# Hybrid decoder layer on eight cores: a ring of 20 weight tiles, shared buffers, and norms whose gains and biases come by TensorE

## The chip, the cores and the metric

The kernel runs on the 8 cores of one Trainium2 chip, each core with its own program copy and its own inputs. The metric is the device time of the slowest core in microseconds (us). Before the change the median of three runs is 377.05 us (376.05 to 377.17).

## The reference

One layer over 512 tokens and 16 meta tokens with 1024 channels; shapes and the branches are shortened here.

```python
h = layer_norm(concat([meta, x]), ln_in_g, ln_in_b)            # 528 rows of 1024
proj = h @ w_in[l]                                             # xr | gate_r | xp | g_logits
y_a = rglru_branch(xr, gate_r, ...) @ w_proj_a[l]              # conv, gates, scan h_t = a_t h_(t-1) + b_t, * gelu(gate)
y_b = pool_branch(xp, pool_w[l], pool_scale[l]) @ w_proj_b[l]  # trailing means over 2/4/8/16 rows
gates = sigmoid(g_logits)
merged = gates[..., :D] * y_a + gates[..., D:] * y_b
h = layer_norm(ALPHA * h + merged @ w_out[l], ln1_g[l], ln1_b[l])
# peer_retrieve: per token and head (8 heads), two score lists of 128 keys
q = h @ w_q[l]; s = q . sub_keys
sv, si = top_k(s, 16); comb = sv[0][:, None] + sv[1][None, :]
cv, ci = top_k(comb, 16); ids = k1 * 128 + k2; wts = softmax(cv)
# peer_experts: 128 experts per token, rows gathered from expert_u and expert_v
z = gelu(h . expert_u[ids]); ffn = sum_e wts[e] * z[e] * expert_v[ids[e]]
out = layer_norm(ALPHA * h + ffn, ln2_g[l], ln2_b[l])[:, 16:]
```

## The kernel before

Each core owns 64 of the 512 tokens. It also computes the recurrence (convolution, gates, scan over 528 rows) for all tokens up to its own, padded at the front so that every core has the same 528 rows. Everything else is done for its own 64 rows. A [64 x 1024] row block is laid out as [128 x 512]: partitions 0 to 63 hold the left half of the channels, 64 to 127 the right half (`halves`).

The program is written per engine, with semaphores by hand, so program order on each engine is the order of work.

**Dense stage (to about 130 us).** SP issues the weight tiles of 512 KB in the fixed order `STREAM` into `ring`, a ring of `RING` = 16 tiles. A tile goes into the place of the tile `RING` before it, so `stream` first waits until that one was used (`used`, or `rnn_split` for tiles of the recurrence, which are split into a high and a low part). The order ends with 4 tiles of wpb, 8 of wpa and 16 of the query weights wq. The recurrence products are made in three passes (L408 to L410: high x high, low x high, high x low). VectorE and ScalarE do the convolution, the gates and the scan; `yat` takes the result. The pool branch uses `pooled`, `xp`, `poolt`, `poolw` and `mixt`.

**Middle (about 130 to 180 us).** The two branches, weighted by tanh gates (`tha`, `thb`), are merged, transposed into `mgt` (one half by ScalarE, one by VectorE) and multiplied by `wo`, on top of alpha times the input row (`O_BANK`). `half_norm` (L1116 to L1140) normalises: per-partition statistics, the pair of partitions of a token averaged by a product with `pair` (L606), deviation by ScalarE, then gain and bias from `lnh`, which holds the norm vectors copied to all 128 partitions by two broadcast transfers (L373). The result `h1` is transposed into `h1t` and multiplied by the query weights (L623) in three pieces `PIECES` of 1, 1 and 2 rounds; each piece is transposed and multiplied by the keys (L637). POOL copies `h1` into `h1dup` by four transfers (L381). `retrieve(rd)` on VectorE finds the top 16 of a round, `decode` turns them into `idx`.

**Expert stage (to the end).** A round has 16 slots; there are 4 rounds, 64 slots. For slot j POOL gathers one row of 2048 values (u and v of one expert) for each of 128 partitions into `uv[:, j % 8]` (L392), 8 buffers. It waits for `idx_ready` and for the release of the buffer (`v_used`). VectorE forms the dot product with `h1dup` (`hidden`, L1250), ScalarE applies GELU (L885), VectorE makes the diagonal (`diagonal`, L1257), TensorE multiplies it with v (L415, [64 x 512] twice). Retrievals 1 to 3 stand in VectorE's order before slots 6, 22 and 38, and take it some 11 us each. ScalarE's exponential of round 0 stands behind its work for all three query pieces; `weigh(0)` on VectorE waits for it ahead of slot 0. The last slot is gathered in two halves, u then v. A second `half_norm` and two stores end the program.

```python
            for j in range(SLOTS):
                if j in RETRIEVE_AT:
                    retrieve(RETRIEVE_AT[j])
                    weigh(RETRIEVE_AT[j])
                hidden(j)

                if 0 < j < SLOTS - 1:
                    diagonal(j - 1)
```

## Time and profile before

| | |
|---|---|
| median of 3 runs | 377.05 us |
| profiled execution, its own time | 377.56 us |
| its span (slowest core, 7) | 375.8 us |
| spans of the other cores | 366.7 to 370.4 us |
| TensorE busy | 268.0 us (71%) |
| VectorE busy | 242.8 us (65%) |
| ScalarE busy | 112.8 us (30%) |
| moved by DMA | 112.75 MB, mean 300 GB/s |
| of it the software queue (POOL) | 73.93 MB |
| of it the hardware queue (SP) | 38.45 MB |

The profile is of one execution. Times in it are us from the core's first instruction; the time of the execution is 1.76 us longer than the span of its slowest core. The page is that of core 7; other cores were asked as well. DMA share is the busy share of a core's 16 DMA engines, and GB/s what they moved. A TensorE matmul of float32 shows as two records. The granted clock (PEclk) is a share of TensorE's full speed.

### The profile page before, as it was taken

To read this page: it belongs to the slowest core of one execution; us is meant where nothing else is said; L and a number is where in the kernel's file an instruction comes from. 1 tells how busy PE (TensorE), PEld (TensorE's weight loads), DVE (VectorE), ACT (ScalarE), POOL (GpSimd) and SP (SyncE) were. 2 spreads that over 40 slices of the span, in tenths; PEclk is the share of its full clock that TensorE was granted. 3 is DMA by queue.
4 is the path that set the end of the run, shared out by engine and by line. 5 is a ranking of instruction groups with operands and counts; after the bars stand their busy time and mean duration, and the time that the engine had idled before them with its cause. 6 is when DMAs were issued, how large, how long until landed. Compare 5 with 4: busy or idle time off the path is not lost.

```text
span 375.8 us, 4062 instructions; the slowest of 8 cores (366.7 to 375.8 us)
## 1 busy us (share of the span) xinstructions
PE 268.0 (71%) x1387; PEld 138.7 (37%) x1387; DVE 242.8 (65%) x605; ACT 112.8 (30%) x243; POOL 85.8 (23%) x84
## 2 busy tenths in 40 slices
PE   3789999999999998844835466445666176666872
PEld 3467898995985446401301000011000010010330
DVE  4989989474999913810699644796447975444464
ACT  2829448459689311100412000121002100000001
POOL 0000000000041002430062734317444064443200
PEclk9889999999999999975585955558555585555598
DMA  7999999927999999999679999999999999999971
GB/s 199 325 329 319 321 330 334 312 110 228 271 268 309 228 241 359 355 317 344 217 222 304 331 334 344 337 344 344 337 342 341 319 337 343 330 352 339 329 329 28
DMA packets 22453, 112.75 MB, mean 300 GB/s; under 512 B 2960, under 2 KB 3216, under 8 KB 14112
## 3 DMA queue, kind: packets, MB, share of 16 engines
q0 software_dynamic: 11008, 73.93, 59.3%
q1 hardware_dynamic: 11136, 38.45, 32.5%
q8 instruction: 11, 0.18, 0.2%
q10 hardware_dynamic: 288, 0.11, 0.1%
q14 instruction: 10, 0.08, 0.1%
HBM read 111.70 MB, written 0.26 MB: 298 GB/s over the span
## 4 chain that ended last, share of the span: by engine, by line
DMA 41%; PE 31%; DVE 14%; issue 6%; SPq 4%; ACT 3%; DVEq 0%; ACTq 0%
DMA uv<-uv_d,idx 28%; PE ps L415 10%; DMA ring<-wq_d 9%; PE ps L408 6%; PE ps L410 6%; PE ps L409 6%; DMA ring<-wgr_d 4%; SPq L340 3%; DVE junk L1250 2%; DVE M L1053 1%; PE ps L540 1%; DVE diag L1257 1%; DVE X L1051 1%; ACT M L765 1%; DVE eq L1159 1%
## 5 line engine op out<-in xcount | busy, mean ns | idle before, releaser
L415 PE MATMUL ps<-uv,diag 128*64 128x512 f32 x256 | 101.6, 906 | 77.2 <-DVE diag L1257 77.1
L1250 DVE CUSTOM_DVE_ANT_0 junk<-h1dup,uv 128x1024 f32<-128x1024 f32 x64 | 78.4, 1225 | 63.2 <-DMA uv<-uv_d,idx 62.6
L392 POOL DMA_INDIRECT uv<-uv_d,idx x63 | 75.0, 1191 | 125.7 <-PE ps L415 112.1
L415 PEld LDWEIGHTS ps<-uv,diag 128*64 128x64 f32 x256 | 18.1, 182 | 157.3 <-DVE diag L1257 153.9
L885 ACT ACTIVATE gz<-z 128x1 f32<-128x1 f32 x64 | 13.0, 203 | 145.0 <-DVE z L1250 145.0
L408 PE MATMUL ps<-ht_hi,whi 128*128 128x256 f32 (+1 forms) x128 | 37.8, 295 | 0.0
L410 PE MATMUL ps<-ht_hi,wlo 128*128 128x256 f32 (+1 forms) x128 | 37.1, 290 | 0.0
L409 PE MATMUL ps<-ht_lo,whi 128*128 128x256 f32 (+1 forms) x128 | 37.0, 289 | 0.0
L369 POOL DMA_DIRECT2D wo<-wo_d x8 | 4.4, 581 | 102.6 <-PE ps L410 102.6
L408 PEld LDWEIGHTS ps<-ht_hi,whi 128*128 128x128 f32 x128 | 24.8, 194 | 3.3 <-issue 2.4
L415 PE MATMUL ps<-ring,ht 128*64 128x512 f32 x96 | 23.4, 617 | 2.6 <-DMA ring<-wgr_d 2.6
L623 PE MATMUL ps<-ring,h1t 128*64 128x256 f32 (+1 forms) x96 | 17.9, 514 | 10.2 <-DMA ring<-wq_d 5.8
L409 PEld LDWEIGHTS ps<-ht_lo,whi 128*128 128x128 f32 x128 | 24.8, 194 | 0.0
L410 PEld LDWEIGHTS ps<-ht_hi,wlo 128*128 128x128 f32 x128 | 24.8, 194 | 0.0
L1257 DVE TENSOR_SCALAR diag<-sel,gz,wts 128x64 f32<-128x64 f32 x64 | 19.9, 310 | 0.3 <-ACT gz L885 0.3
L1017 DVE SCALAR_TENSOR_TENSOR X<-xrp,par,X 128x528 f32<-128x528 f32 x24 | 18.5, 769 | 0.8
L408 PE MATMUL ps<-xc_hi,whi 128*128 128x256 f32 (+1 forms) x64 | 18.5, 289 | 0.5 <-ACT RT L750 0.5
L410 PE MATMUL ps<-xc_hi,wlo 128*128 128x256 f32 (+1 forms) x64 | 18.2, 284 | 0.0
L409 PE MATMUL ps<-xc_lo,whi 128*128 128x256 f32 (+1 forms) x64 | 18.2, 284 | 0.0
L461 PE MATMUL ps<-ident 128*128 128x128 f32 x83 | 13.5, 320 | 3.0 <-DMA ident<-ident_d 3.0
L916 DVE TENSOR_TENSOR wlo<-ring,whi 128x1024 fp32r<-128x1024 f32 x12 | 14.6, 1219 | 0.8 <-ACT whi L680 0.8
L461 PEld LDWEIGHTS ps<-ident 128*128 128x128 f32 x83 | 11.3, 166 | 8.9 <-issue 5.9
(178 smaller groups left out, 361.6 us busy)
## 6 DMA issues: line engine op xcount, KB each, us to landing
ring<-wgl_d SPq DMA_DIRECT2D x16, 512.0 KB, 18.0
ring<-wq_d SPq DMA_DIRECT2D x16, 512.0 KB, 23.7
ring<-wrnn_d SPq DMA_DIRECT2D x12, 512.0 KB, 16.1
ring<-wgr_d SPq DMA_DIRECT2D x8, 512.0 KB, 17.7
ring<-wpa_d SPq DMA_DIRECT2D x8, 512.0 KB, 7.7
wo<-wo_d POOLq DMA_DIRECT2D x8, 512.0 KB, 10.4
ring<-wxp_d SPq DMA_DIRECT2D x4, 512.0 KB
ring<-wpb_d SPq DMA_DIRECT2D x4, 512.0 KB, 4.3
```

The lines of the kernel that those rows point to most:

```text
L392: G.indirect_dma_start(uv[:, j % BUFS, :], None, uv_d, bass.IndirectOffsetOnAxis(ap=idx[:, j:j + 1], axis=0))\
L408: mm(out, lhi, rhi, start=start, stop=False)
L409: mm(out, lhi, rlo, start=False, stop=False)
L410: return mm(out, llo, rhi, start=False, stop=stop)
L415: last = mm(ps[half * OWN:(half + 1) * OWN, bank, :], stationary, tile[:, half * HD:(half + 1) * HD], start=start, stop=stop)
L461: nc.tensor.transpose(ps[:, bank, 0:P], ident[:, :], ident[:, :])
L623: last = mm(ps[half * OWN:(half + 1) * OWN, Q_BANK[n], 0:width], h1_rows(k), ring[:, ring_slot(name), col:col + width], start=k == 0, stop ...
L885: S_.activation(gz[:, j:j + 1], z[:, j:j + 1], ACT.Gelu_apprx_tanh).then_inc(gz_ready, 1)
L916: V.tensor_tensor(wlo[:, m % 2, :], ring[:, ring_slot(("rnn", m)), :], whi[:, m % 2, :].bitcast(F32), ALU.subtract).then_inc(rnn_split, 1)
L1017: ins = V.scalar_tensor_tensor(y, x[:, k:k + SEQ], w[k], y, ALU.mult, ALU.add)
L1250: V.tensor_tensor_reduce(junk[:, :], h1dup[:, :], uv[:, j % BUFS, 0:D], 1.0, 0.0, ALU.mult, ALU.add, z[:, j:j + 1]).then_inc(z_ready, 1)
L1257: V.tensor_scalar(diag[:, j % 2, :], sel2[:, :], gz[:, j:j + 1], wts[:, j:j + 1], ALU.mult, ALU.mult)\
```

## The change

- The ring has 20 tiles. To make room, `xp` and `mixt` share the buffer of `poolt`; `yat`, `tha`, `thb` and `poolw` lie in chunks of `X` that are no longer used; `h1` and `htown` lie in other dead areas. So `poolw` is loaded later, after the last row transposes, and a few waits are added for the overlaps (tanh after the third recurrence output, convolution 7 after the pool product).
- The norm vectors are loaded as one row per half (`ln_rows`, 8 KB each) instead of 128; TensorE spreads a row with a column of ones (`norm_rows`). For the first norm the transposed gains and biases are also made (`ln1_cols`), so that `xn`, the row without gain and bias, is transposed and the gain and bias are applied to the transposed pieces, in eight pieces of 64 columns. `h1` follows behind.
- `h1dup` is made by two products with `pair` between the first and second query piece and two copies of ScalarE (scale 2), not by transfers.
- The output product takes the chunks in `OUT_ORDER`, ScalarE's half of `mgt` first.
- The statistics of input tile 1 are made by ScalarE.
- In `retrieve` the pair sums stand behind the index of slot 0.
- The value product is made in four pieces of 256 columns over two banks, and the last two slots are gathered as u, u, v, v halves. The last norm takes its first half's statistics before the second half is done.
- Fewer warm-up matmuls stand in the middle (`WARM`).

```diff
-RING = 16
+RING = 20
...
-WARM = (16, 8, 16, 3, 8)
+WARM = (16, 1, 4, 8)
+
+SPLIT_SLOTS = 2
+
+OUT_ORDER = (0, 1, 4, 5, 2, 3, 6, 7)
...
+    yat = place("yat", [P, C, OWN], F32, in_chunk(0))
+    tha = place("tha", [P, HD], F32, in_chunk(1))
+    thb = place("thb", [P, HD], F32, in_chunk(2))
+    poolw = place("poolw", [P, POOL_GROUPS, P], F32, in_chunk(C - 1))
+    ln1_rows = place("ln1_rows", [P, P], F32, [at_a + 3 * SEQ * 4])
+    squares = place("squares", [P, D], F32, [r[0]])
...
-            sp.dma_start(poolw[:, :, :], poolw_d).then_inc(pool_in, 16)
             for constant, source_d in ((pair, pair_d), (sel2, sel_d), (iota, iota_d)):
                 sp.dma_start(constant[:, :], source_d).then_inc(const_in, 16)
-            stream(STREAM[POS[("xp", 0)]:])
-            sp.wait_ge(out_ready, 2)
+            for half in range(2):
+                sp.dma_start(ln1_rows[half * C:(half + 1) * C, :], ln_d[half, 0:D].rearrange("(c d) -> c d", d=P))\
+                    .then_inc(ln1_in, 16)
+            stream(STREAM[POS[("xp", 0)]:POS[("rnn", 5)]])
+            sp.wait_ge(tr_done, 2 * NT)
+            sp.dma_start(poolw[:, :, :], poolw_d).then_inc(pool_in, 16)
+            stream(STREAM[POS[("rnn", 5)]:])
+            sp.wait_ge(out_ready, 1)
...
-                G.dma_start(lnh[half * OWN:(half + 1) * OWN, :, :, :].rearrange("p n k d -> p (n k d)"),
-                            ln_d[half:half + 1, :].partition_broadcast(OWN)).then_inc(lnh_in, 16)
+                G.dma_start(ln_rows[half * OWN:half * OWN + 1, :, :, :].rearrange("p n k d -> p (n k d)"),
+                            ln_d[half:half + 1, :]).then_inc(ln_in, 16)
 
             G.dma_start(keys[:, :, :], keys_d).then_inc(keys_in, 16)
-
-            pool.wait_ge(h1_ready, 2)
-            for copy in range(2):
-                for half in range(2):
-                    G.dma_start(h1dup[copy * OWN:(copy + 1) * OWN, half * HD:(half + 1) * HD],
-                                h1[half * OWN:(half + 1) * OWN, :]).then_inc(h1dup_in, 16)
 
             for j in range(SLOTS):
...
-                if j < SLOTS - 1:
+                if j < SLOTS - SPLIT_SLOTS:
                     G.indirect_dma_start(uv[:, j % BUFS, :], None, uv_d,
                                          bass.IndirectOffsetOnAxis(ap=idx[:, j:j + 1], axis=0))\
                         .then_inc(uv_in[j % BUFS], 16)
-                else:
-
-                    rows = uv_d.rearrange("e (h d) -> (e h) d", h=2)
-                    for half, arrived in enumerate((uv_in[j % BUFS], last_v_in)):
-                        G.indirect_dma_start(uv[:, j % BUFS, half * D:(half + 1) * D], None, rows,
-                                             bass.IndirectOffsetOnAxis(ap=last_idx[:, half:half + 1], axis=0))\
-                            .then_inc(arrived, 16)
+            rows = uv_d.rearrange("e (h d) -> (e h) d", h=2)
+            for half in range(2):
+                for i in range(SPLIT_SLOTS):
+                    slot = (SLOTS - SPLIT_SLOTS + i) % BUFS
+                    G.indirect_dma_start(uv[:, slot, half * D:(half + 1) * D], None, rows,
+                                         bass.IndirectOffsetOnAxis(ap=last_idx[:, half, i:i + 1], axis=0))\
+                        .then_inc(last_v_in[i] if half else uv_in[slot], 16)
...
+            pe.wait_ge(ln1_in, 32)
+            nc.tensor.transpose(ps[:, COLS_BANK, 0:2 * C], ln1_rows[0:2 * C, :], ident[0:2 * C, 0:2 * C]).then_inc(cols_done, 1)
...
-            pe.wait_ge(mgt_dve, 1)
             pe.wait_ge(wo_in, 16 * C)
             merged_rows = chunk_of(mgt)
-            for k in range(C):
-                last = halves(O_BANK, merged_rows(k), wo[:, k, :], False, k == C - 1)
+            for k in OUT_ORDER:
+                if k == 2:
+                    pe.wait_ge(mgt_dve, 1)
+                last = halves(O_BANK, merged_rows(k), wo[:, k, :], False, k == OUT_ORDER[-1])
             last.then_inc(o_done, 1)
+
+            def norm_rows(n, i):
+
+                for half in range(2):
+                    at = half * OWN
+                    last = mm(ps[at:at + OWN, LN_BANK[n][i], :], ones[at:at + 1, :], ln_rows[at:at + 1, n, i, :],
+                              start=True, stop=True)
+                last.then_inc(spread, 1)
+
+            pe.wait_ge(ln_in, 32)
+            pe.wait_ge(ones_ready, 1)
+            norm_rows(0, 0)
             keep_warm(WARM[1], S_BANK[0])
-
             pe.wait_ge(const_in, 48)
             pe.wait_ge(pst_ready, 1)
             mm(ps[:, PST_BANK[0], 0:2], pair[:, :], nstat[:, 0, 0:2], start=True, stop=True).then_inc(pst_done, 1)
+            norm_rows(0, 1)
             keep_warm(WARM[2], S_BANK[0])
-            square_transposes(H1T_BANK, h1, h1t_done, ready=h1_ready)
-            keep_warm(WARM[3], S_BANK[0])
-            pe.wait_ge(h1t_act, 1)
-            pe.wait_ge(h1t_dve, 1)
+            square_transposes(H1T_BANK, xn, h1t_done, ready=xn_ready)
...
+                    if n == 0:
+                        copy = k % 2 + 2 * (k // (C // 2)) + 1
+                        pe.wait_ge(h1t_dve if k % 4 // 2 else h1t_act, copy)
...
+                    pe.wait_ge(h1_ready, 1)
+                    for half in range(2):
+                        own = slice(half * OWN, (half + 1) * OWN)
+                        mm(ps[:, DUP_BANK[half], :], pair[own, :], h1[own, :], start=True, stop=True).then_inc(h1dup_done, 1)
+
+            for part, bank in enumerate(F_BANK):
+                mm(ps[:, bank, 0:QUARTERS], alpha_ident[:, :], h1[:, part * QUARTERS:(part + 1) * QUARTERS],
+                   start=True, stop=False)
+            norm_rows(1, 0)
+            norm_rows(1, 1)
...
+                for part, bank in enumerate(F_BANK):
+                    for half in range(2):
+                        at = D + half * HD + part * QUARTERS
+                        last = mm(ps[half * OWN:(half + 1) * OWN, bank, 0:QUARTERS], diag[:, j % 2, :],
+                                  uv[:, j % BUFS, at:at + QUARTERS], start=False, stop=j == SLOTS - 1)
+                    if part == 0 and j == SLOTS - 1:
+                        last.then_inc(first_done, 1)
+                last.then_inc(v_used, 1)
...
+                        act.wait_ge(h1dup_done, half + 1)
+                        S_.activation(h1dup[:, half * HD:(half + 1) * HD], ps[:, DUP_BANK[half], :], ACT.Copy, scale=2.0)\
+                            .then_inc(h1dup_ready, 1)
...
+            act.wait_ge(h1_ready, 1)
+            act.wait_ge(spread, 3)
+            S_.activation(gain[:, :], ps[:, LN_BANK[1][0], :], ACT.Copy).then_inc(gain_ready, 1)
...
-            def half_norm(n, row, bank, ready):
+            def whole_stats(n):
 
                 st = nstat[:, n, :]
-                ch.done(V.bn_stats(stats[:, n, 0:6], ps[:, bank, :]))
-                ch.wait()
-                V.bn_aggr(st[:, 0:2], stats[:, n, 0:6]).then_inc(pst_ready, 1)
+                ch.wait()
...
+            ch.done(V.bn_stats(stats[:, 0, 0:6], ps[:, O_BANK, :]))
+            whole_stats(0)
+            inverse_deviation(0)
+            for half in range(2):
+                cols = slice(half * QUARTERS, (half + 1) * QUARTERS)
+                V.tensor_scalar(xn[:, cols], ps[:, O_BANK, cols], nstat[:, 0, 2:3], nstat[:, 0, 8:9],
+                                ALU.subtract, ALU.mult).then_inc(xn_ready, 1)
+            dve.wait_ge(cols_ready, 1)
             dve.wait_ge(h1t_done, 2)
-            V.tensor_copy(h1t[:, QUARTERS:], ps[:, H1T_BANK[1], 0:QUARTERS]).then_inc(h1t_dve, 1)
+            for k in (2, 3, 6, 7):
+                at = k % 4 * P + k // 4 * OWN
+                V.tensor_scalar(h1t[:, at:at + OWN], ps[:, H1T_BANK[1], at - QUARTERS:at - QUARTERS + OWN],
+                                ln1_column(0, k), ln1_column(1, k), ALU.mult, ALU.add).then_inc(h1t_dve, 1)
+            dve.wait_ge(spread, 2)
+            dve.wait_ge(xn_ready, 2)
+            ch.done(V.tensor_tensor(h1[:, :], xn[:, :], ps[:, LN_BANK[0][0], :], ALU.mult))
+            ch.wait()
+            V.tensor_tensor(h1[:, :], h1[:, :], ps[:, LN_BANK[0][1], :], ALU.add).then_inc(h1_ready, 1)
...
+            dve.wait_ge(first_done, 1)
+            ch.done(V.bn_stats(stats[:, 1, 0:6], ps[:, F_BANK[0], 0:QUARTERS]))
             dve.wait_ge(v_used, SLOTS)
-            half_norm(1, final[:, :], F_BANK, out_ready)
+            ch.done(V.bn_stats(stats[:, 1, 6:12], ps[:, F_BANK[1], 0:QUARTERS]))
+            whole_stats(1)
+            dve.wait_ge(gain_ready, 1)
+            dve.wait_ge(spread, 4)
+            ch.wait()
+            for part, bank in enumerate(F_BANK):
+                cols = slice(part * QUARTERS, (part + 1) * QUARTERS)
+                ch.done(V.scalar_tensor_tensor(final[:, cols], ps[:, bank, 0:QUARTERS], nstat[:, 1, 2:3],
+                                               gain[:, cols], ALU.subtract, ALU.mult))
+            inverse_deviation(1)
+            V.scalar_tensor_tensor(final[:, :], final[:, :], nstat[:, 1, 8:9], ps[:, LN_BANK[1][1], :],
+                                   ALU.mult, ALU.add).then_inc(out_ready, 1)
```

On TensorE, from the output product to the second query piece, before (`pair` products L606, warm-up L461, transposes L455, queries L623):

```order
L461 MATMUL ps<-ident 128x128 x8
L606 MATMUL ps<-nstat,pair 128x2 [waits pst_ready,const_in]
L461 MATMUL ps<-ident 128x128 x16
L455 MATMUL ps<-ident,h_64 128x128 [waits h1_ready]
L455 MATMUL ps<-ident,h_64 128x128
L455 MATMUL ps<-ident,h_64 128x128 [waits h1_ready]
L455 MATMUL ps<-ident,h_64 128x128
L461 MATMUL ps<-ident 128x128 x3
L623 MATMUL ps<-ring,h1t 64x256 [waits ring_in4,h1t_dve,h1t_act]
```

and with the change:

```order
L632 MATMUL ps<-ln_rows,ones 64x512 [waits ones_ready,ln_in]
L632 MATMUL ps<-ln_rows,ones 64x512
L482 MATMUL ps<-ident 128x128
L642 MATMUL ps<-nstat,pair 128x2 [waits pst_ready,const_in]
L632 MATMUL ps<-ln_rows,ones 64x512 x2
L482 MATMUL ps<-ident 128x128 x4
L476 MATMUL ps<-ident,xn 128x128 [waits xn_ready]
L476 MATMUL ps<-ident,xn 128x128
L476 MATMUL ps<-ident,xn 128x128 [waits xn_ready]
L476 MATMUL ps<-ident,xn 128x128
L660 MATMUL ps<-ring,h1t 64x256 [waits ring_in12,h1t_act]
```

Norm rows take the place of warm-up matmuls, the transposes read `xn`, and the first query product waits for one piece of ScalarE alone.

On SP, after the three small constants, before:

```order
L353 DMA poolw<-poolw_d 128x512
L355 DMA pair<-pair_d 128x128
L355 DMA sel_53<-sel_d 128x64
L355 DMA iota<-iota_d 128x16
L340 DMA ring<-wxp_d 128x1024 [waits used] x2
L340 DMA ring<-wxp_d 128x1024 [waits rnn_split]
L340 DMA ring<-wxp_d 128x1024 [waits used]
```

and with the change:

```order
L376 DMA iota<-iota_d 128x16
L378 DMA ln_rows<-ln_d 8x128 x2
L362 DMA ring<-wxp_d 128x1024 x4
L362 DMA ring<-wgl_d 128x1024 [waits used] x2
L382 DMA poolw<-poolw_d 128x512 [waits tr_done]
L362 DMA ring<-wrnn_d 128x1024 [waits rnn_split]
```

The four wxp tiles wait for nothing now, and `poolw` stands behind them and behind a wait for the row transposes.

## Rows read from the trace of the kernel before

**Rows 1.** Spans of the cores (us from first to last instruction).
```profile
core 0: 369.8 us, clock 0.781
...
core 7: 375.8 us, clock 0.773
```

**Rows 2.** Stretches: length, busy PE, PEld, DVE, ACT, POOL, PEclk, DMA share, GB/s; three of core 0, then 6, 7.
```profile
75.00:88.00 13.00, 13.00 (x105) 12.08 (x105) 10.11 (x14) 7.55 (x15) 0.00 (x0) 1.00 0.44 151
...
180.00:190.00 10.00, 1.48 (x6) 0.20 (x4) 8.76 (x42) 1.75 (x4) 1.88 (x2) 0.71 0.99 341
190.00:360.00 170.00, 99.97 (x266) 21.55 (x268) 103.32 (x276) 18.36 (x64) 62.26 (x52) 0.60 0.99 336
...
180.00:190.00 10.00, 1.70 (x8) 0.28 (x4) 9.24 (x48) 2.84 (x4) 3.43 (x4) 0.84 0.99 383
...
180.00:190.00 10.00, 8.91 (x34) 3.20 (x34) 8.36 (x18) 3.65 (x8) 2.01 (x2) 0.60 0.41 151
```

**Rows 3.** Timeline of core 0: start, us, engine, line, operation, out<-in, count.
```profile
153.23 3.62 PE L623 MATMUL ps<-ring,h1t 128*64 128x256 f32 x32
...
155.62 1.00 POOL L392 DMA_INDIRECT uv<-uv_d,idx  x1 [6.63 <-DVE idx L1209]
...
158.73 7.23 PE L623 MATMUL ps<-ring,h1t 128*64 128x512 f32 x32
...
170.18 1.22 DVE L1250 CUSTOM_DVE_ANT_0 junk<-h1dup,uv 128x1024 f32<-128x1024 f32 x1
...
180.73 1.23 DVE L1250 CUSTOM_DVE_ANT_0 junk<-h1dup,uv 128x1024 f32<-128x1024 f32 x1 [1.46 <-DMA uv<-uv_d,idx]
...
195.97 1.02 POOL L392 DMA_INDIRECT uv<-uv_d,idx  x1 [11.42 <-PE ps L415]
```

**Rows 4.** DMA queues of core 0 in 150:160, then in 160:170: packets, MB, share.
```profile
q1 hardware_dynamic: 717, 2.60, 77.5%
...
q1 hardware_dynamic: 46, 0.15, 4.4%
```

**Rows 5.** Timeline of POOL on core 7, gathers 0 and 8.
```profile
153.71 1.00 POOL L392 DMA_INDIRECT uv<-uv_d,idx  x1 [6.64 <-DVE idx L1209]
...
187.72 1.89 POOL L392 DMA_INDIRECT uv<-uv_d,idx  x1 [23.86 <-PE ps L415]
```

**Rows 6.** Timeline of TensorE on core 7.
```profile
30.94 0.72 PE L444 MATMUL ps<-ident,htok 80*128 80x80 f32 x8
...
175.41 1.98 PE L623 MATMUL ps<-ring,h1t 128*64 128x512 f32 x4 [2.92 <-DMA ring<-wq_d]
...
322.75 1.98 PE L415 MATMUL ps<-uv,diag 128*64 128x512 f32 x4 [1.42 <-DVE diag L1257]
```

**Rows 7.** Timeline of SP's queue on core 0.
```profile
78.90 10.79 SPq L340 DMA_DIRECT2D ring<-wpb_d  x4
```

**Rows 8.** DMA queues of core 7 in 120:135.
```profile
DMA packets 806, 3.51 MB, mean 234 GB/s; under 512 B 97, under 2 KB 97, under 8 KB 661
```

**Rows 9.** Timeline of core 0 from the output product to the queries.
```profile
142.85 0.70 DVE L1119 BATCH_NORM_STATS2 stats<-ps 128x6 f32<-128x512 f32 x1 [7.23 <-PE ps L415]
...
145.74 0.88 DVE L1139 SCALAR_TENSOR_TENSOR h<-h,nstat,lnh 128x256 f32<-128x256 f32 x2
...
147.68 3.67 PE L623 MATMUL ps<-ring,h1t 128*64 128x256 f32 x32 [0.23 <-issue]
```

**Rows 10.** Timeline of VectorE on core 0 at the end.
```profile
358.04 1.23 DVE L1250 CUSTOM_DVE_ANT_0 junk<-h1dup,uv 128x1024 f32<-128x1024 f32 x1 [1.48 <-DMA uv<-uv_d,idx]
...
359.77 1.22 DVE L1250 CUSTOM_DVE_ANT_0 junk<-h1dup,uv 128x1024 f32<-128x1024 f32 x1
...
362.76 0.70 DVE L1119 BATCH_NORM_STATS2 stats<-ps 128x6 f32<-128x512 f32 x1 [1.18 <-PE ps L415]
```

**Rows 11.** DMA queues of core 7 in 165:180.
```profile
q1 hardware_dynamic: 51, 0.17, 3.9%
```

**Rows 12.** Groups of instructions on the page of core 7: busy us, mean ns | idle before.
```profile
L415 PEld LDWEIGHTS ps<-uv,diag 128*64 128x64 f32 x256 | 18.1, 182 | 157.3 <-DVE diag L1257 153.9 <-issue 3.3
```

156 lines of the change are left out of this document (92 added, 64 removed).

## The prediction

> **What bounds the kernel now.** I read the spans first. Core 7 sets the time: 375.8 us, while core 0 needs 369.8 [rows 1]. So there are two questions: what bounds every core, and what core 7 loses on top.
>
> Next the view by stretches of time. From 190 to 360 us core 0 moves 336 GB/s with its DMA engines 0.99 busy, while TensorE is busy for 100 and VectorE for 103 of 170 us [rows 2]. That is the expert stage: 64 slots, each a gather of 128 rows of 8 KB, 1.0486 MB, so 1.0486 / 0.337 = 3.11 us a slot. The stage is a stream of transfers, and its end is the start of that stream plus 64 x 3.11 = 199 us plus a tail. Everything that shortens the path to the first gather counts in full, and so does every byte that other transfers put into the stream once it runs.
>
> Then the timeline of a usual core [rows 3]. Core 0 issues gather 0 at 155.62. Its query weights are there in time (32 records without a gap from 158.73), it works on slot 0 at 170.18, and slot 5 arrives only at 180.73: the transfers bound it. Query weights still use the queues after gather 0 is issued: 2.60 MB of them in 150 to 160 us and 0.15 MB in 160 to 170 [rows 4].
>
> Core 7 is different. It issues gather 0 earlier, at 153.71, but gather 8 only at 187.72 [rows 5], because its last query tile is multiplied at 175.41 after a wait for the transfer [rows 6]. ScalarE's exponential for the softmax weights stands behind the third query piece in program order, and VectorE does not start slot 0 without it. With all eight buffers full its transfers run dry: 151 GB/s in 180 to 190 us, while core 6 then moves 383 [rows 2].
>
> The earlier stage has a hole too. In 75 to 88 us core 0 moves only 151 GB/s [rows 2], because SP issues four wpb tiles over 10.79 us from 78.90 [rows 7]: it waits for ring tiles to be released. And in 120 to 135 us core 7's queues are full, yet move 234 GB/s [rows 8]; the broadcast of the norm vectors (two transfers of 64 rows of 8 KB from one row) is in that stretch.
>
> **The change, part by part.**
> (1) Ring of 20. Every weight tile is issued against the release four tiles earlier, so 4 x 0.524 = 2.1 MB move into the hole at 75 to 88 us, 6.2 us of transfer at 337 GB/s. TensorE is busy throughout that hole and gains nothing by itself. SP now also waits for the last row transposes before poolw; those end at 31.7 us [rows 6], when SP is still issuing tiles into full queues, so this costs nothing; were it later, the tiles already queued would cover it.
> (2) The norm vectors come as two rows (16 KB, not 1.05 MB) and h1dup is made by TensorE and ScalarE, not by 0.5 MB of transfers: 1.57 MB, 4.7 us at 337 GB/s, somewhat more at the rate of [rows 8]. With (1) the last query weights land some 11 us sooner, before gather 0 on core 0, where they were about done at 161. What this gives is only the part that stood in the gathers' way: of the 2.60 MB, three tenths fall after 157 us, with 0.15 MB later 0.93 MB, 2.8 us at most, nothing at least. I take 2.2, nearer the upper end, since those bytes shared the queues with gathers for certain.
> (3) The chain to gather 0. The output product starts on ScalarE's half of mgt without waiting for VectorE's, 0.45 us. From the statistics at 142.85 to the first query matmul at 147.68 there are 4.83 us [rows 9]. Now normalising waits for no gain: the copy of the statistics is gone, the full pass ahead of the reciprocal is gone, and the two passes of 0.44 become two of 0.42 with gain and bias applied in the eight column pieces after the transposes. I count 3.8 us, a gain of 1.0. Slot 0's index is computed ahead of the pair sums: 0.3. Against it 0.25 us for a small transpose and a copy of sixteen columns in the dense stage. TensorE's four norm row products fill places of removed warm-up matmuls. Sum 1.5; bounds 0 and 2.2.
> (4) Between the query pieces TensorE makes h1dup, two products of 512 columns, 1.1 us; ScalarE evacuates it twice for 0.6. That eats the head start of (3), so slot 0 is worked on at about 169.6 instead of 170.18, plus a gain copy ahead of the first GELU, which waits for a norm product: about 1 us on ScalarE. The cover is the stream: slot 5 is late by DMA, not by VectorE. Without that cover it would cost 1 to 3 us (rival C).
> (5) The value product in four pieces of 256 columns. 32 records of 256 columns took 3.62 us and 32 of 512 took 7.23 [rows 3]: time goes by columns, so nothing. At the lower of its clocks a slot takes 1.98 us [rows 6] out of 3.11.
> (6) The tail. The last two slots come as u halves, then v halves, so both dot products are done before the last bytes. On core 0 slot 62 starts at 358.04, slot 63 at 359.77, statistics at 362.76 [rows 10]: 4.7 us after slot 62 was complete, with VectorE in the way. Now only the last product follows the last landing, and half of the statistics is done ahead: 0.8 us less. Bounds 0 and 1.5. The final norm has about as much work as before.
> (7) The first norm's square sums on ScalarE: TensorE then waits for a gate tile anyway (first stage bound by transfers), so nothing; bounds 0.3 either way.
>
> **Sum.** Core 0: 1.5 + 2.2 + 0.8 = 4.5 us, span 365.3. Core 7 starts its stream two microseconds before core 0, and its dry stretch goes with the late tile, so it falls to some 365 and no longer decides. With a spread between cores of a few tenths the slowest is 365.6, and with the 1.76 us that lie outside the span (377.56 to 375.8) **367.3 us**. The profiled execution is 0.5 us above the median of the runs, 377.05, so this is 9.7 us, 2.6% below that median. Less than 0.3%, 1.1 us, could not be told from no change.
>
> That core 6 gains what core 7 leaves [rows 2] says that neighbours share bandwidth. The Trainium skill (HBM Reference, Specifications (TRN2)) says that two cores of a domain share it, with about 358 GB/s for each when both stream. The trace agrees on the sharing, but shows 336, not 358; by the page's figure a slot would be an estimated 2.93 us, 64 slots 11.5 us less and the time near 356.
>
> **Rivals.**
> A (0.60): as above, 365 to 369.
> B (0.10): the stream is faster than I take it, since no core now runs dry and restarts. 383 GB/s on core 6 [rows 2] shows that more is possible, but beside an idle neighbour; core 0, with its neighbours fed, shows 341 and 336. At 345 a slot is 3.04 us, 64 x 0.07 = 4.5 us less: 362.8. The page's figure would be the far end of this.
> C (0.12): a new wait takes over. Slot 0 waits for norm products and the gain copy, retrieval 1 starts late on VectorE, gather 13 is issued late. The 13 slots before it last 13 x 3.11 = 40.4 us from about 155.8, to 196.2, and before it went out at 195.97 [rows 3], 25.8 us after slot 0. If slot 0 gains nothing and the retrieval no time either, gather 13 goes out there and its data need some 2 to 3 us more: 2 to 3 us run dry, 370. Against it: slots 3 to 5 now wait less for transfers, which should bring retrieval 1 forward by 2 us.
> D (0.14): core 7's late tile stays. Its last 51 weight packets, 0.17 MB, came in 165 to 180 us [rows 11], long after the bulk, and I do not know that gathers did it. For it: core 7's weights were issued about when core 0's were. Then only (3), (6) and part of (2) remain on it: 373. The Trainium skill (DMA: Bandwidth & Descriptors, Queues, rings and completion order) says that an engine takes turns between queues packet by packet; by that the gathers halve what the weights get, which would support A. The shares in [rows 4] allow it but do not show turns.
> E (0.04), slower: TensorE becomes the bound of the slots. Eight weight loads instead of four, 182 ns each [rows 12]. If none hides, 1.98 + 4 x 0.182 = 2.71 us, still under 3.11, so it decides only above 0.28 us for each extra load. At 0.36 a slot is 3.4 us: 64 x 0.3 = 19 us on top of the forecast, 386.
>
> **The numbers.** Likeliest 367.3. The range takes in B at 362.8 and C at 370 with the bounds of (2) and (6), 362.5 to 371.5; D and E are left out, 0.18. Faster: A, B, C and most of D, 0.94; the same 0.02; slower 0.04.
>
> **What would show it.** Right: in 75 to 88 us clearly over 151 GB/s; on every core the query weights landed by gather 0 and no gap before the last query piece; gather 8 at 175 us or before on core 7; gather 0 at about 152.2 (core 7) and 154.1 (core 0); slots still 3.1 us apart; cores within about 2 us of each other. Wrong: a core with under 300 GB/s in any 10 us after its first slot, VectorE waiting for GELU rather than for transfers, or value products ending over 3.1 us apart by themselves.

## The result, and the profile after

The changed kernel takes 373.35 us, the median of 5 runs (372.23 to 374.30), against 377.05 us for the kernel before; the ratio is 0.9911 with a 95% interval of 0.9885 to 0.9937. That is faster by 0.9%, where 2.6% was forecast (367.3 us), and outside the forecast range of 362.5 to 371.5. Its profiled execution took 373.17 us, 2.1 us of them outside the span. Below, figures from one chip, on which some cores ran at a lower granted clock than the rest in most executions, are of its undisturbed cores alone, those with a mean granted clock of 0.775 or more.

The spans of its cores:

```profile
core 0: 368.5 us, clock 0.782
core 1: 371.1 us, clock 0.786
core 2: 367.9 us, clock 0.787
...
core 4: 367.8 us, clock 0.791
...
core 7: 371.1 us, clock 0.788
```

Core 7 came down from 375.8 to 371.1 us, core 0 only from 369.8 to 368.5 [rows 1]. The eight spans averaged 369.6 us before and 369.3 after. So the slowest core gained 4.7 us and the mean core 0.3: two different effects, to be followed apart.

The stretches of time, with the columns of [rows 2]; four of core 0, two of core 1, one of core 7:

```profile
75.00:88.00 13.00, 13.00 (x97) 10.65 (x97) 9.88 (x13) 8.92 (x17) 0.00 (x0) 1.00 0.89 294
145.00:154.00 9.00, 8.04 (x62) 4.44 (x60) 4.28 (x19) 2.13 (x5) 0.76 (x1) 0.90 0.01 2
...
190.00:360.00 170.00, 101.91 (x504) 46.28 (x504) 102.53 (x270) 18.61 (x65) 62.19 (x53) 0.60 0.98 330
200.00:350.00 150.00, 87.24 (x400) 37.80 (x400) 88.33 (x239) 15.30 (x54) 57.06 (x49) 0.56 0.99 335
...
171.50:177.30 5.80, 5.74 (x14) 1.93 (x12) 2.73 (x6) 1.64 (x2) 0.00 (x0) 0.50 1.01 340
180.00:190.00 10.00, 4.65 (x34) 2.38 (x30) 9.52 (x41) 1.89 (x4) 5.84 (x5) 0.84 0.92 284
...
120.00:135.00 15.00, 14.86 (x86) 7.28 (x84) 11.90 (x21) 7.43 (x10) 0.00 (x0) 1.00 1.00 329
```

Read the last column. The hole at 75 to 88 us is filled, 294 GB/s for 151, and 120 to 135 us carries 329 on core 7 for 234 [rows 8]. But a new hole stands behind it: in 145 to 154 us core 0's DMA engines are 0.01 busy. All query weights have landed, and the indices of the first gathers don't exist yet. Before, hardware transfers still ran after 150 us [rows 4]. From 190 to 360 us core 0 moves 330 GB/s for 336 [rows 2].

What the engines do there, in the timeline (start, us, engine, line, operation, out<-in, count, idle before it and what ended it); core 0, then gathers 0 and 8 of core 7:

```profile
140.26 0.70 DVE L1220 BATCH_NORM_STATS2 stats<-ps 128x6 f32<-128x512 f32 x1 [6.70 <-PE ps L436]
...
144.44 4.79 PE L660 MATMUL ps<-ring,h1t 128*64 128x256 f32 x32
...
153.25 1.01 POOL L413 DMA_INDIRECT uv<-uv_d,idx  x1 [34.14 <-DVE idx L1300]
...
155.68 0.96 POOL L413 DMA_INDIRECT uv<-uv_d,idx  x1 [1.43 <-DVE idx L1272]
...
157.83 7.04 PE L660 MATMUL ps<-ring,h1t 128*64 128x512 f32 x32
...
169.97 1.22 DVE L1345 CUSTOM_DVE_ANT_0 junk<-h1dup,uv 128x1024 f32<-128x1024 f32 x1
...
175.90 0.94 POOL L413 DMA_INDIRECT uv<-uv_d,idx  x1 [11.80 <-PE ps L697]
...
154.32 1.01 POOL L413 DMA_INDIRECT uv<-uv_d,idx  x1 [34.50 <-DVE idx L1300]
...
176.54 1.88 POOL L413 DMA_INDIRECT uv<-uv_d,idx  x1 [11.58 <-PE ps L697]
```

Gather 0 is issued at 153.25 on core 0 for 155.62 [rows 3], but at 154.32 on core 7 for 153.71 [rows 5]. Over the eight cores its mean issue went from 154.75 to 153.62 us (this row on every core). No core waits for a query weight: on core 0 the last query piece runs without a gap from 157.83. Gather 8 leaves at 176.54 on core 7, which had it at 187.72.

The mean core can be split at two points. Gather 0 is issued 1.1 us earlier. From there to the last landing of expert rows it takes 207.2 us for 205.4. From the last landing to the end it takes 8.5 us for 9.4. Together that is the 0.3 us gained: the stream itself, which was to be shorter, got longer.

On six of the eight cores TensorE's granted clock fell just ahead of the first query product. Core 0, then core 2, one of the two where it did not, with that product and gather 0 behind it:

```profile
143.50:146.50 3.00, 2.98 (x14) 1.56 (x15) 2.11 (x7) 1.29 (x4) 0.00 (x0) 0.50 0.01 5
...
143.50:146.50 3.00, 2.93 (x23) 1.65 (x23) 2.39 (x7) 1.29 (x4) 0.00 (x0) 1.00 0.14 59
...
140.78 0.70 DVE L1220 BATCH_NORM_STATS2 stats<-ps 128x6 f32<-128x512 f32 x1 [6.70 <-PE ps L436]
...
144.73 3.67 PE L660 MATMUL ps<-ring,h1t 128*64 128x256 f32 x32
...
152.42 1.01 POOL L413 DMA_INDIRECT uv<-uv_d,idx  x1 [32.80 <-DVE idx L1300]
```

The product takes 3.67 us at a granted clock of 1.00, as before, and 4.45 to 5.36 us on the six others. Statistics to gather 0 takes 11.64 us on cores 2 and 4 and 12.76 to 13.33 on the rest; before, it took 12.77 on all eight, each at 1.00. TensorE was busy in that stretch (2.98 of 3.00 us) and had just made the output product and the norm rows, with 5 warm-up matmuls where the kernel before has 27.

Core 1 shows a wait that did not exist before. Its gain copy on ScalarE, the GELU's follower on VectorE, and gather 8:

```profile
173.56 3.68 PE L632 MATMUL ps<-ln_rows,ones 1*64 1x512 f32 x8
...
175.64 0.60 ACT L959 ACTIVATE xn<-ps 128x512 f32<-128x512 f32 x1 [4.51 <-PE ps L632]
...
177.79 0.31 DVE L1352 TENSOR_SCALAR diag<-sel,gz,wts 128x64 f32<-128x64 f32 x1 [3.34 <-ACT gz L964]
...
180.92 1.88 POOL L413 DMA_INDIRECT uv<-uv_d,idx  x1 [15.97 <-PE ps L697]
```

On core 0, as on the six others, the eight records of row products for the last norm (L632) took 1.93 us; here 3.68, in a stretch with a granted clock of 0.50, the 1.2 GHz level, after TensorE had stood idle for 2.01 us for a copy of the third query. The gain copy stands behind them and ahead of the first GELU, so the first diag comes at 177.79 us (core 0: 173.21), VectorE waits 3.34 us for a GELU, gather 8 leaves at 180.92, and 180 to 190 us carries 284 GB/s.

### The profile page after: what moved, and what is told of

Its sections match the earlier page's. It is cut to its first block, busy times and chain, and to the rows that moved or that the text cites. A ratio compares the mean times of both kernels' runs of the same rounds, so it can differ in the third digit from the quotient of the medians.

```text
span 371.1 us, 4603 instructions; the slowest of 8 cores (367.8 to 371.1 us)
## 1 busy us (share of the span) xinstructions
PE 269.3 (73%) x1644; PEld 163.5 (44%) x1644; DVE 243.9 (66%) x602; ACT 117.8 (32%) x254; POOL 81.7 (22%) x81
## 4 chain that ended last, share of the span: by engine, by line
PE 40%; DMA 34%; DVE 12%; issue 6%; ACT 4%; SPq 2%; POOL 1%; POOLq 0%; DVEq 0%; ACTq 0%
DMA uv<-uv_d,idx 25%; PE ps L697 8%; PE ps L429 6%; PE ps L436 6%; PE ps L431 6%; PE ps L430 6%; DMA ring<-wgr_d 5%; PE ps L660 4%; DMA uv<-uv_d,last_idx 4%; DVE M L1135 1%; SPq L362 1%; PE ps L563 1%; PE ps L476 1%; PE ps L632 1%; DVE X L1133 1%
## 5 line engine op out<-in xcount | busy, mean ns | idle before, releaser
L697 PE MATMUL ps<-uv,diag 128*64 128x256 f32 x512 | 105.0, 565 | 81.4 <-DVE diag L1352 80.2
L697 PEld LDWEIGHTS ps<-uv,diag 128*64 128x64 f32 x512 | 45.9, 195 | 139.2 <-DVE diag L1352 114.3
L413 POOL DMA_INDIRECT uv<-uv_d,idx x62 | 71.4, 1152 | 148.0 <-PE ps L697 102.5
L429 PE MATMUL ps<-ht_hi,whi 128*128 128x256 f32 (+1 forms) x128 | 37.0, 289 | 0.0
L660 PE MATMUL ps<-ring,h1t 128*64 128x256 f32 (+1 forms) x96 | 16.1, 494 | 0.0
L482 PE MATMUL ps<-ident 128*128 128x128 f32 x61 | 11.0, 338 | 3.4 <-DMA ident<-ident_d 3.4
L429 PEld LDWEIGHTS ps<-xc_hi,whi 128*128 128x128 f32 x64 | 12.0, 188 | 1.6 <-issue 0.8
## 6 DMA issues: line engine op xcount, KB each, us to landing
wo<-wo_d POOLq DMA_DIRECT2D x8, 512.0 KB, 10.8
```

The lines of the kernel that those rows point to most:

```text
L413: G.indirect_dma_start(uv[:, j % BUFS, :], None, uv_d, bass.IndirectOffsetOnAxis(ap=idx[:, j:j + 1], axis=0))\
L429: mm(out, lhi, rhi, start=start, stop=False)
L660: last = mm(ps[half * OWN:(half + 1) * OWN, Q_BANK[n], 0:width], h1_rows(k), ring[:, ring_slot(name), col:col + width], start=k == 0, stop ...
L697: last = mm(ps[half * OWN:(half + 1) * OWN, bank, 0:QUARTERS], diag[:, j % 2, :], uv[:, j % BUFS, at:at + QUARTERS], start=False, stop=j = ...
```

## Theories

**H, the hole.** The end follows the stream, and the stream begins with gather 0. Bytes taken out of its way count only as far as they would outlast the moment when gather 0's data begin; beyond that they only make the hole longer. **F**, the forecast's second term: the ring's 2.1 MB and the 1.57 MB saved are worth at least 2 us. **G**: the gain copy makes a core late, and the slowest core pays. **P**: the four-piece value product slows the stream; in 200 to 350 us the gathers' queue carried 337.3 GB/s before and 334.2 after, the mean of the eight cores (all queues of core 0: 338 and 335). Rates below are of that queue too.

"Mean core" below is the average span over cores and executions, with a standard error; it tells tenths where the slowest core doesn't. The kernel before is measured anew on each chip, and ratios are to it. On three further chips its mean core took 369.0, 369.0 and 368.6 us, and its time was 372.4 to 372.9. So the absolute times expected below, which start from the first chip's 373.35, lie some 3 us high; what compares is the distance to the kernel before.

## The experiments

**Ring of 16.**

```diff
-RING = 20
+RING = 16
```

> The changed kernel with the ring back at 16 weight tiles, nothing else undone. In the changed kernel every query weight has landed by 144 to 147 us and the DMA engines then stand idle until the first gather's data at 154 to 157 us, a hole of about 10 us, in which 336 GB/s would carry 3.4 MB. Theory H (the hole): bytes moved ahead of gather 0 buy nothing once they are out of its way; the 2.1 MB that the ring no longer brings early fall into the hole, 75:88 drops back to about 150 GB/s, the hole fills until about 150 us, gather 0 issues at the same time within 0.5 us, and the time is that of the changed kernel within 1 us (372.5 to 374.5, ratio to before 0.988 to 0.994). Rival F (the forecast): the bytes brought early by the ring count one for one, up to 2.1 MB or 6 us, and at least the 2.2 us of its second term: 375.5 or more.

Measured 370.75 us against 372.91 before, ratio 0.9922 (0.9889 to 0.9955); mean core 366.5 ± 0.2, 2.5 us under the kernel before. The last weight lands at 150 to 152 us. The changed kernel was not run on this chip; on the others its mean core lies 2.1 to 2.4 us under the kernel before. So undoing the ring costs nothing that shows: H, not F.

**Norm rows broadcast by the transfer again.**

```diff
-            G.dma_start(ln_rows[half * OWN:half * OWN + 1, ...],
-                        ln_d[half:half + 1, :])
+            G.dma_start(ln_rows[half * OWN:(half + 1) * OWN, ...],
+                        ln_d[half:half + 1, :].partition_broadcast(OWN))
```

> The changed kernel with the norm rows broadcast to 128 partitions by the transfer again (1.05 MB more on the software queue, late in the recurrence); what is computed stays the same. Theory H: the last query weight lands some 3 us later, at 147 to 150 us, still ahead of gather 0, and the time stays within 0.6 us of the changed kernel (372.7 to 374.0). Rival F: 1.05 MB at 336 GB/s are 3.1 us, of which two thirds count by the forecast's second term: 1.5 to 2 us slower, about 375.

370.85 us, ratio 0.9960 (0.9933 to 0.9988); mean core 366.7 ± 0.15. The median is the ring run's, and the mean core is 2.2 us under the kernel before, within the changed kernel's range. H again, though the ratio by itself would leave room for a cost of about 1 us in the slowest core.

**Gain copy behind the first slots.** In TensorE's loop `norm_rows(1, 0)` and `norm_rows(1, 1)` follow slot 2's product, in ScalarE's the copy follows slot 4's GELU.

> The changed kernel with the two row products of the last norm moved on TensorE behind slot 2's value product, and the copy of the gain on ScalarE moved behind the GELU of slot 4; so neither stands ahead of the first GELU. Theory G (a new wait): on core 1 the first diag came at 177.8 us because ScalarE's copy waited for row products that TensorE ran in 3.7 us at the low clock, gather 8 issued at 180.9 us, and 180:190 carried 284 GB/s instead of 330; undone, gather 8 issues by 177 us on every core, no core falls under 320 GB/s in 180:190, and the slowest core gains 1 to 1.5 us: 371.5 to 372.8. Rival: the first slots catch up anyway and other cores end last by as much (cores 6 and 7 had gather 8 at 175.7 and 176.5 and ended at 370.7 and 371.1): no difference, 373.0 to 373.7.

370.08 us, ratio 0.9914 (0.9885 to 0.9943); mean core 366.3 ± 0.2, slowest core on average 368.1 ± 0.25 where the three beside it had 368.7 to 369.3. In the trace gather 8 leaves by 177.0 us on all cores and no core carries under 331 GB/s in 180 to 190; the other three each had a core at 274 to 306. So G exists. It is worth 0.6 to 1.2 us on the slowest core against these three, each of which has an edit of its own; a run below, against the changed kernel itself, gives 0.3.

**Value product in two pieces of 512 columns.**

```diff
-                for part, bank in enumerate(F_BANK):
-                    for half in range(2):
-                        at = D + half * HD + part * QUARTERS
-                        last = mm(ps[..., bank, 0:QUARTERS], diag[:, j % 2, :],
-                                  uv[:, j % BUFS, at:at + QUARTERS], ...)
-                last.then_inc(v_used, 1)
+                halves(F_BANK, diag[:, j % 2, :], uv[:, j % BUFS, D:2 * D], False, j == SLOTS - 1)\
+                    .then_inc(v_used, 1)
```

> The changed kernel with the value product of a slot back in two pieces of 512 columns in one bank, and the last statistics after the whole product. Theory P (TensorE's reads disturb the stream): the mean rate over all cores in 200:350 was 337.2 GB/s before and 334.2 after, and the weight loads' busy time doubled in that stretch; with two pieces the rate is back at 336.5 to 337.5, worth 1.3 to 1.8 us, less about 0.5 us in the tail: 372.0 to 372.6. Rival Q (the rate has another cause, or differs from chip to chip): rate at 333 to 335, and the time 0.3 to 0.7 us longer than the changed kernel by the tail alone: 373.6 to 374.1.

371.34 us, ratio 0.9935 (0.9909 to 0.9961); mean core 366.8 ± 0.2. The rate in 200 to 350 us was 337.1 GB/s, but so it was in the three beside it, which have four pieces (336.9 to 337.5). P falls. The stretch from the last landing to the end is 8.8 us here and 8.5 in those three: the four pieces give 0.3 us there.

**The changed kernel and the kernel before, traced on one chip.**

> The changed kernel once more, as the measure for the runs beside it. On the chip of the first four runs the kernel before took 372.9 us and its mean core 369.0 us, and all four kernels near the changed one had mean cores of 366.3 to 366.8. Theory H and its rivals agree here: mean core 2.2 to 2.8 us below that of the kernel before on the same chip, ratio 0.989 to 0.995.

> The kernel before, for its trace on the chip that also runs the others of this group. If the drop of the steady rate from 337.2 to 334.2 GB/s (200:350, mean of the cores) between the two first traces belonged to the change, it shows here again, 2 to 3 GB/s above the changed kernel beside it; if it belonged to the chip, both lie within 1 GB/s. And core 7's 14 us of delay at gather 8 (187.7 us) is either there again on some core (a standing trait of the kernel before) or no core has gather 8 later than 181 us.

Undisturbed cores: 366.3 ± 0.2 changed, 368.6 ± 0.2 before, 2.2 us less. Rates in 200 to 350: 336.8 and 338.3 GB/s over all eight cores, so 1.5 apart: between my two cases. The kernel before again has one core with a starved query tile, now core 2. TensorE, gather 8, and the stretch:

```profile
171.98 1.97 PE L623 MATMUL ps<-ring,h1t 128*64 128x512 f32 x4 [3.27 <-DMA ring<-wq_d]
...
184.29 1.89 POOL L392 DMA_INDIRECT uv<-uv_d,idx  x1 [19.10 <-PE ps L415]
...
180.00:190.00 10.00, 7.12 (x21) 1.74 (x20) 9.75 (x31) 2.40 (x7) 4.79 (x4) 0.70 0.71 237
```

It waited 3.27 us for a weight tile at 171.98, sent gather 8 at 184.29 and ran dry: [rows 5, 6] on another core. In no trace of the changed kernel did a query weight land later than 147.3 us, and no query product waited for one. In the first pair of traces that wait is the whole of the slowest core's gain: without the starved core the slowest before would have been at 370.4 us, under the 371.1 with the change. Which edit did it is not shown: with ring and broadcast both undone (next run, and once more below) the weights land at 153 to 159 us and still no query product waits for one. The transfers of `h1dup` were not put back.

**Both byte edits undone together** (the first two diffs); once more below, on another chip.

> The changed kernel with 16 weight tiles and with the norm rows broadcast by the transfer again: what the ring brought early and the 1.05 MB are undone together, the rest stays. Theory H: the two together shift the last query weight from 145 us to 153 or 154 us, just about to gather 0's first data at 154 to 156 us; so they cost at most the last part, 0 to 1 us against the changed kernel. Rival F (the forecast): 1.5 us for the bytes and 2 us for the ring, 3 us or more.

Undisturbed cores 366.0 ± 0.2 us, for 366.3 in the changed kernel: no cost.

**A delay ahead of gather 0.**

```diff
+                    for _ in range(5):
+                        ch.done(V.tensor_copy(junk[:, 0:HD], xn[:, :]))
+                        ch.wait()
                     V.scalar_tensor_tensor(idx[:, 0:1], sif[:, 0, 0:1], float(KEYS), sif[:, 1, 0:1], ...)
```

> The changed kernel with five copies of 128x512 elements on VectorE, one after the other, ahead of gather 0's index; by the row of such an operation, 0.68 us, they put gather 0 and all behind it in that stretch off by 2.5 to 3.5 us. Theory H: with the queues empty ahead of it, gather 0 is the only thing that starts the stream, so the time grows by the whole delay, 2.5 to 3.5 us against the changed kernel. Rival L (late slots matter, the start does not): the stream catches up behind the first eight gathers and less than half of the delay shows, under 1.5 us.

Undisturbed cores 368.4 ± 0.25 us, 2.1 more than the changed kernel. The copies took 2.27 us, here in the trace of the same kernel run again below:

```profile
153.21 2.27 DVE L1300 COPY junk<-xn 128x512 f32<-128x512 f32 x5
```

I had priced them by an operation of two sources that reads PSUM (0.68 us); these copies took 0.45 each. The delay shows nearly whole.

**The changed kernel with one split slot, with the old retrieval order, and with late work.**

> The changed kernel once more, as the measure for the three beside it. In the runs so far its undisturbed cores took 366.4 us on average against 368.6 for the kernel before on the same chip, and its last-landing core was often one with gather 8 issued at 179 us or later. Expected again: mean core 2 to 3 us under the kernel before; ratio 0.989 to 0.996.

> The changed kernel with only the last slot gathered in halves, as before. From the last landing of expert rows to the end of the span the kernel before takes 9.5 to 9.6 us and the changed one 8.5 us. If that 1.1 us is the work of the two split slots, it comes back here to 9.2 us or more (the four-piece product and the early half of the statistics stay, worth some 0.3), and the time is 0.5 to 1.1 us longer than the changed kernel. Rival: the tail is bound by the last landing alone, and splitting one more slot only costs smaller packets; the time is the same or up to 0.5 us shorter.

> The changed kernel with the order of the retrieval as before: the pair sums run ahead of the index search on VectorE again, so gather 0 is issued about 0.3 us later, but gather 1 follows it after 1.93 us instead of 2.43, so 0.2 us earlier. If gather 0 alone starts the stream, the time is 0.3 us longer; if the stream only gets its rate with gather 1 and later ones, it is 0 to 0.2 us shorter. Either way within 0.5 us of the changed kernel; the mean core tells, not the slowest.

> The changed kernel with three moves: the last norm's row products and gain copy behind the first slots (as in the third run), the exponential of round 0 ahead of the third query piece on ScalarE, and the old order of the retrieval. The exponential no longer stands behind the third query's copies, so slot 0 starts on VectorE by 168 us instead of 170 and gather 8 is issued by 176 us on every undisturbed core. If the late cores of the changed kernel come from a late gather 8 (Theory G), none falls under 320 GB/s in 180:190 and the slowest core lies 0.7 to 1.5 us under the changed kernel's, the mean core 0.2 to 0.5 us under it. Rival: the spread between the cores has other causes; the slowest core stays within 0.3 us of the changed kernel's.

Changed kernel: 370.65 us, ratio 0.9944 (0.9918 to 0.9971), mean core 366.9 ± 0.2, 2.05 under before. One split slot (`SPLIT_SLOTS = 1`): 371.67 us, 0.9964 (0.9938 to 0.9990), mean core 367.1 ± 0.2. In the traces the stretch from the last landing to the end is 9.14 us for 8.49, but the last three slots' bytes took 10.0 us for 10.8. So splitting a second slot gives 0.65 us behind the last landing and puts that landing off: 0.2 us on the mean core, within its error, and 1.0 in the median time, with overlapping intervals. Old order (`sums_of_pairs` ahead of the index search): 370.13, 0.9934 (0.9902 to 0.9966), mean core 366.4 ± 0.2; gathers 0 and 1 of core 0:

```profile
153.97 1.01 POOL L413 DMA_INDIRECT uv<-uv_d,idx  x1 [34.57 <-DVE idx L1302]
155.90 0.96 POOL L413 DMA_INDIRECT uv<-uv_d,idx  x1 [0.93 <-DVE idx L1272]
```

1.93 us apart, not the 2.43 of the changed kernel (153.25 and 155.68): the early index of slot 0 had been paid for by all the others. Its mean core is 0.5 us under the changed kernel's, less than two standard errors of the difference. Late work (gain copy late, exponential ahead of the third query, old order): 369.98, 0.9937 (0.9916 to 0.9958), mean core 366.8 ± 0.1, slowest core 368.3 ± 0.2 on average for 368.65 ± 0.2. Gather 8 leaves at 169.5 to 175.5 us, and the gain is within the interval: my 0.7 to 1.5 us was wrong. Over the two experiments G is a matter of the slowest core alone, at 0.3 to 1.2 us.

**What a byte costs by its place.** Four more tiles, 2.1 MB, behind the last query weight; in the second kernel only once slot 0's index is ready.

```diff
             stream(STREAM[POS[("rnn", 5)]:])
+            sp.wait_ge(idx_ready, 1)    # the second kernel only
+            for e in range(4):
+                i = len(STREAM) + e
+                sp.wait_ge(used, CONSUMED[STREAM[i - RING]])
+                sp.dma_start(ring[:, i % RING, :], source(("q2", e))).then_inc(extra_in, 16)
+            sp.wait_ge(extra_in, 64)
```

> The changed kernel, as the measure for the three beside it. Expected: mean core 2.0 to 2.6 us under the kernel before on the same chip.

> The changed kernel with the ring of 16 and the broadcast of the norm rows back, both, as in the seventh run. Theory H: 0 to 0.6 us longer than the changed kernel, mean core as well. Rival F (the forecast's second term): 2 us or more.

> The changed kernel with four more tiles (2.1 MB) loaded behind the last query weight, into ring tiles that nobody reads again; the result does not depend on them. They fall into the hole: the last weight lands at about 150 to 152 us instead of 145, still ahead of gather 0's data. Theory H: the time stays within 0.5 us. Rival F (every byte ahead of the gathers counts at the stream's rate): up to 6 us, at least 2.

> The same four tiles (2.1 MB), but issued only once the index of slot 0 is ready, so they share the queues with the first gathers. Theory H: here each byte does stand in the stream's way, 2.1 MB at 337 GB/s are 6.2 us; up to 1.2 us of it may vanish in the slow first 10 us of the stream (2.95 MB where 3.37 fit), so 4.5 to 6.2 us longer than the changed kernel. Rival S (the start-up leaves much room, and late gathers catch up): under 3 us.

All four on one chip, kernel before 372.45 us, its mean core 368.6 ± 0.1:

| kernel | us | ratio (95%) | mean core |
|---|---|---|---|
| changed | 370.01 | 0.9929 (0.9897 to 0.9962) | 366.1 ± 0.2 |
| both byte edits undone | 371.21 | 0.9942 (0.9912 to 0.9971) | 366.3 ± 0.1 |
| 2.1 MB in the hole | 370.18 | 0.9932 (0.9907 to 0.9957) | 366.0 ± 0.1 |
| 2.1 MB behind the index | 374.52 | 1.0047 (1.0022 to 1.0072) | 370.3 ± 0.1 |

The DMA queues of core 5 in 145:154, for these four in order, and the hardware queue of the last one in 154:170 (packets, MB, rate or share):

```profile
DMA packets 1, 0.02 MB, mean 2 GB/s; under 512 B 0, under 2 KB 0, under 8 KB 0
...
DMA packets 756, 2.76 MB, mean 306 GB/s; under 512 B 86, under 2 KB 86, under 8 KB 755
...
DMA packets 494, 1.79 MB, mean 198 GB/s; under 512 B 61, under 2 KB 61, under 8 KB 493
...
DMA packets 1, 0.02 MB, mean 2 GB/s; under 512 B 0, under 2 KB 0, under 8 KB 0
...
q1 hardware_dynamic: 576, 2.10, 40.5%
```

0.02, 2.76, 1.79 and 0.02 MB in the hole, and the first three end alike, within 0.3 us on the mean core. In the second kernel the last weights landed at 153.5 to 159.3 us, on most cores behind gather 0's first data, and even that does not show. The same 2.1 MB behind the index cost 4.2 us on the mean core and 4.5 in the time, of 6.2 at the stream's rate; that the rest went into the 1.7 to 3 us between gather 0's issue and its data is plausible and not shown. From gather 0's issue to the last landing the four kernels took 204.5, 204.6, 204.7 and 208.8 us, the mean of the cores in one trace each. H is shown on the mean core, F falls. For the slowest core the byte edits are less settled: its average is 367.9 ± 0.4 in the changed kernel and 368.8 ± 0.3 with both undone.

**The delay again, and the smallest edits together.**

> The changed kernel with five copies of 128x512 elements on VectorE ahead of the index of slot 0, as in the eighth run. In four runs beside the kernel before, the changed kernel's mean core lay 2.0 to 2.5 us under it. In the eighth run's trace gather 0 was issued at 155.5 us on the undisturbed cores, some 2.2 us later than usual. Theory H: the mean core loses those 2 to 2.5 us again and comes within 0.5 us of the kernel before's; ratio 0.998 to 1.002. Rival L (the stream catches up): the mean core stays 1 us or more under the kernel before.

> The changed kernel with the last norm's row products and gain copy behind the first slots, and the pair sums ahead of the index search again. By Theory H gather 0 comes 0.3 us later and gather 1 0.2 us earlier, which is within 0.2 us of nothing; by Theory G the slowest core gains 0.3 to 0.8 us as no gather 8 is late. Together 0 to 0.8 us under the changed kernel: mean core 2.0 to 2.8 us and slowest core 2.5 to 3.5 us under the kernel before. If the gain is under 0.3 us on both, the late gather 8 is no cost that shows.

Of cores 0 to 3, the undisturbed ones here: before 369.5 ± 0.2, delay 369.5 ± 0.3, small edits 367.5 ± 0.1 us. A delay of 2.27 us eats the whole gain of the change. The small edits lie 2.1 us under before, as the changed kernel does on other chips; it was not run beside them. No version here is shown to beat it.

## Why the prediction was wrong

**What bounds the kernel** was right: the experts' stage is a stream from gather 0 to a tail, and the delay runs show it. **(1)** filled the hole at 75 to 88 us as predicted, poolw's wait included. On core 0 the last query weight landed at 143.9 us, 20.6 sooner than before, where some 11 were forecast: the weights did move out of the way.

**(2) is the step that failed**, with 2.2 us forecast and 0.2 ± 0.2 measured for ring and broadcast. It took core 0's late weights for every core's and gave them 2.2 us. With 2.60 MB in 150 to 160 us [rows 4] it took a straight three tenths as falling after 157. On core 0 that was not even too much: 1.20 MB fell in 157 to 170. But four of the seven others had 0.02 to 0.28 MB there:

```profile
q1 hardware_dynamic: 340, 1.20, 24.3%
...
q1 hardware_dynamic: 84, 0.28, 5.3%
...
q1 hardware_dynamic: 6, 0.02, 0.3%
```

And even where weights still run after the index, part of them moves in the gap before gather 0's data. Undone, ring and broadcast together cost 0.2 ± 0.2 us on the mean core. h1dup's 0.52 MB were not put back by themselves; for them nothing is shown.

**(3)** gave 1.1 us of its 1.5, and in part by luck: gather 0 went from 154.75 to 153.62 us on the mean here (153.2 and 153.4 in the traces of two other chips, without a trace of the kernel before). Behind the statistics it forecast 1.3 us, 1.0 for the norm and 0.3 for the index. On the cores that kept a granted clock of 1.00 it got 1.13 of them (12.77 to 11.64 us up to gather 0), so the counting was nearly right; over the eight cores it got 0.14. On core 0, from the statistics (140.26) to the first query product (144.44) there are 4.2 us, for 4.83 before [rows 9] and 3.8 forecast, and that product takes 4.79 for 3.67 at the lower clock. This is a second step that failed: it let the norm rows fill the places of removed warm-up matmuls at no cost. In four traces of the changed kernel the clock kept 1.00 there on 6 of the 30 undisturbed cores; in two of the kernel before, on all 14. It costs 1.0 us on the mean core. That the missing warm-up matmuls, or the one-row products in their place, let the clock fall is not shown, as no run puts them back. What made up for it is 1.0 us ahead of the statistics, where 0.2 was forecast: 0.5 from the output product's start, as forecast, and 0.5 from an earlier end of the dense stage, which (3) had not in it. Nor had it seen that gather 1 now comes 0.5 us later behind gather 0. The single forecasts, 152.2 on core 7 and 154.1 on core 0, missed by 2.1 and 0.9 us: a core's place among the eight changes from trace to trace.

**(4)** had the gain copy's price, about 1 us, at the high clock only. On core 1 it was 4.5 us, and the sign I named for rival C, VectorE waiting for a GELU, is there. Its cost on the slowest core is the 0.3 to 1.2 us above. **(5)** held: nothing. **(6)**, 0.8 us: from the last landing to the end 8.5 us for 9.4, so right in size, 0.65 of it by the second split slot and 0.3 by the four pieces. But the second split puts the last landing off, and against one split slot 0.2 us are left on the mean core. **(7)** was not tested.

**The sum over cores failed too.** It let the slowest core be 0.3 us above a usual one. In the changed kernel it lies 1.7 to 2.0 us above the mean core, on the three chips where this can be read. On two of them the account closes within 0.5 us: mean core 368.8, less 1.5 for the chain (153.2 and 153.4 for 154.75, which is of another chip), 0.2 to 0.8 for the tail and 0.2 for (2), is 366.3 to 366.9, measured 366.9 and 366.1; with 1.8 for the slowest core and 2.0 outside the span that makes 370.1 to 370.7, measured 370.65 and 370.01.

On the chip of the first measurement both kernels were slower: in its trace the kernel before had one core starved and late (375.8 us where its mean was 369.6), and in the changed one all cores moved 334.2 GB/s for 337.3, which is 1.8 us over 64 slots. The first gave the change more than elsewhere, the second took most of the mean core's gain. With it the sum closes there: 365.3 forecast for a usual core, 2.0 more for (2), 0.4 for (3) and 1.8 for the rate are 369.5, measured 369.3. The cause of the rate stays open. It is not the value product's four pieces, and on other chips the changed kernel ran at 336.8 to 338.3. But in both pairs of traces on one chip it is the slower one, by 3.1 and 1.5 GB/s, so that the change itself costs some of it is not ruled out.

Of the signs named, the cores were to lie within about 2 us of each other, and lie 3.3 apart; gather 8 was to leave core 7 by 175 us, and left at 176.54; and the first sign of being wrong, under 300 GB/s, is there on core 1 with 284.

Of the rivals, **D** (the late tile stays) is refuted; that its 373 is near the measured 373.35 is chance. **B** (345 GB/s) is refuted too, **C** came true on one core of this trace, **E** did not come: the slots stay bound by transfers. The sentence from the Trainium skill (HBM Reference, Specifications (TRN2)), about 358 GB/s for a core when both of a domain stream, is not met: 333 to 340 on any core in 200 to 350 us, in 18 traces.

The Trainium skill (DMA: Bandwidth & Descriptors, Specifications) gives about 1 us from a GpSimd issue to the first byte. The trace disagrees for these gathers, though queues are idle. Core 0, right behind the issue at 153.25 us:

```profile
153.30:154.90 1.60, 1.60 (x18) 1.04 (x16) 1.42 (x8) 0.16 (x1) 0.95 (x1) 1.00 0.00 0
```

0 GB/s; over the eight cores the data begin 1.7 to 2.9 us after the start of the issue, whose own record lasts 1.01 us.

## What to carry to other kernels

Ask of every byte that a change moves or saves what the queue would do instead: if it would stand idle waiting for an index, the byte was free. Price a stage that starts late by the first instruction that can start it. When work takes the place of warm-up matmuls, look at the granted clock behind it on every core, and let the price of losing it stand in the sum. And a chip of eight cores ends with its slowest: forecast the mean core and the spread apart, from all eight, not from one "usual" core.
